# Moving the start addresses of the on-chip buffers by a few words in a two-block transformer kernel

### What does this kernel compute?

```python
def peer_ffn(h, w_q, sub_keys, u, v):
    q = (h @ w_q).astype(f32).reshape(bsz, s, PEER_HEADS, 2, PEER_DKEY // 2)
    scores = jnp.einsum('bshpd,hpnd->bshpn', q, sub_keys.astype(f32))
    ...
    expert = jnp.take_along_axis(cand_idx, pos, axis=-1)
    gates = jax.nn.softmax(top, axis=-1)
    ...
    def one_chunk(args):
        hc, ec, gc = args
        act = jax.nn.gelu(jnp.einsum('td,ted->te', hc, u[ec]).astype(f32), approximate=False)
        return jnp.einsum('te,ted->td', (gc * act).astype(v.dtype), v[ec])

def first_block(x, ...):
    for layer in range(DEPTH):            # DEPTH = 2
        ...
        y = hybrid_mixer(h, ...) if layer % 2 == 0 else mla_mixer(h, ...)
        x = x + g1 * y
        h = rmsnorm(x, norm_ffn[layer]) * (1.0 + sc2) + sh2
        x = x + g2 * peer_ffn(h, ...)
    return rmsnorm(x, final_norm)

def second_block(x, mem, ...):
    h = x
    for i in range(DEPTH):
        hn = rmsnorm_2(h, ln_mix[i])
        (aq, ak, av, hy, gq, gk, gv, go, glr, gates) = split_cols(hn @ w_in[i], IN_SPLITS)
        ...
        h = h + mixed @ w_out[i]
        h = h + memory_cross_attention(...)
        hn = rmsnorm_2(h, ln_mlp[i])
        h = h + jnp.square(jax.nn.relu(hn @ mlp_w1[i])) @ mlp_w2[i]
    return h
```

### What was edited?

Only addresses change. `uvr` gets 56 words more, and fillers of 16, 24 and 24 words stand ahead of `ht`, `high` and `hot` (the one ahead of `high` was 120 before; `high` itself grows by 24). The first words afterwards are `big` 0, `uvr` 32768, `xt` 41024, `ht` 43088, `high` 45160, `hot` 47256, `consts` 49312. Modulo 64 words (256 bytes), before and after: `uvr` 0 and 0, `xt` 8 and 0, `ht` 8 and 16, `high` 0 and 40, `hot` 0 and 24, `consts` 8 and 32. In `uvr`, the third slot of high expert weights moves by 8 words, the expert lists behind the experts by 64, and the high activations and scratch of the linears from 6152 to 6144 and from 4104 to 4096.

```diff
--- before.py
+++ after.py
@@ -162,11 +162,13 @@
         rest_r = sb("rest_split", NKEY * T - RING * RING_W, F32R)
         NORM_W = DC * T + 6 * T
         SPLIT_W = D_FF // P * T
-        uvr, uvr_r = two_views("uvr", UV_RING * UV_W + 8)
+        uvr, uvr_r = two_views("uvr", UV_RING * UV_W + 64)
         xt, xt_r = two_views("xt", DC * T)
+        sb("phase_of_low", 16)
         ht, ht_r = two_views("ht", DC * T)
-        sb("phase_of_high", 120)
-        high, high_r = two_views("high", 2 * D)
+        sb("phase_of_high", 24)
+        high, high_r = two_views("high", 2 * D + 24)
+        sb("phase_of_hot", 24)
         hot, hot_r = two_views("hot", 2 * 2 * GRP * P)
         sb("phase_of_consts", 8)
         consts, consts_r = two_views("consts_sb", sum(CONST_COLS.values()))
@@ -1223,7 +1225,7 @@
             z.o = parts(uvr[:, 4096:5120])
             z.t1, z.t2 = uvr[:, 5120:5376], uvr[:, 5376:5632]
             z.tmp = parts(uvr[:, 5632:6144])
-            z.h_high = parts(uvr_r[:, 6152:8200])
+            z.h_high = parts(uvr_r[:, 6144:8192])
 
             z.aq, z.ak = parts(at(0, 1024)), parts(at(1024, 1024))
             z.av = at(2048, 1024).rearrange("p (m n) -> p m n", m=TM)
@@ -2034,12 +2036,12 @@
             z.gates = [z.chosen[t][2] for t in range(TM)]
             z.sum = uvr[:, at:at + 8]
             z.by_token = uvr[:, at + 8:at + 8 + 3 * T].rearrange("p (w t) -> p w t", w=3)
-            assert at + 8 + 3 * T <= UV_RING * UV_W
+            assert at + 8 + 3 * T <= UV_RING * UV_W + 64
             return z
 
         PEER_TAIL = 88
         EXPERTS, HIGHS, PRODUCTS, HOTS, TILES = 5, 3, 4, 2, 3
-        AFTER_EXPERTS = 6 * D
+        AFTER_EXPERTS = 6 * D + 64
         zp = peer_places()
         chunks = big[:].rearrange("p (j t) -> p j t", t=T)
         by_token = zp.by_token
@@ -2056,7 +2058,7 @@
         sums = hot[:].rearrange("p (b n) -> p b n", n=512)
         sum_banks = (4, 6, 5, 7)
         LOW_PHASE = ((0,) * EXPERTS,) * DEPTH
-        HIGH_PHASE = ((0, 0, 0),) * DEPTH
+        HIGH_PHASE = ((0, 0, 8),) * DEPTH
 
         def high_places(L):
             h0, h1, h2 = HIGH_PHASE[L]
@@ -2568,7 +2570,7 @@
 
         def second_places():
             z, r = Z(), Scratch(True)
-            r.more = 6152
+            r.more = 6144
             z.sq, z.rs6 = r.mat(8), r.mat(6)
             z.rs = z.rs6[:, 0:4, :]
             after_norm = (r.at, r.more)
@@ -2579,7 +2581,7 @@
             after_f = (r.at, r.more)
             back = lambda to: rewind(r, to)
 
-            z.h1, z.h2, z.ang, z.turns, z.net = (uvr[:, 6152 + T * k:6152 + T * (k + 1)] for k in range(5))
+            z.h1, z.h2, z.ang, z.turns, z.net = (uvr[:, 6208 + T * k:6208 + T * (k + 1)] for k in range(5))
             z.P, z.Q, z.A = (r.get(2048).rearrange("p (m o n) -> p m o n", m=TM, o=2) for _ in range(3))
             halves = lambda v: [v[:, 0:512], v[:, 512:1024]]
             row = lambda m: big[:, SCR + after_norm[0] + 1024 * m:SCR + after_norm[0] + 1024 * m + 1024]
@@ -2597,7 +2599,7 @@
             pad_at = base + 4360
             z.pad = at(pad_at, 12 * 258).rearrange("p (c n) -> p c n", n=258)
             u_at = pad_at + 12 * 258
-            z.u0, z.u12 = parts(at(u_at, 1024)), parts(uvr[:, 6152:8200])
+            z.u0, z.u12 = parts(at(u_at, 1024)), parts(uvr[:, 6144:8192])
             z.u = [z.u0[:, c, :] for c in range(4)] + [z.u12[:, c, :] for c in range(8)]
             z.go = parts(at(u_at + 1024, 1024))
             assert u_at + 2048 <= SCR_N
@@ -2630,9 +2632,9 @@
             z.y_high = [split_at_(base + 1024 * k, 1024) for k in range(3)]
             z.y_low = [split_at_(after_norm[0] + 1024 * k, 1024) for k in range(3)]
             z.mix_high, z.mix_low = split_at_(base + 3072, 2048), split_at_(base + 5120, 2048)
-            z.mn, z.mn_low = parts(uvr[:, 6152:8200]), parts(uvr_r[:, 6152:8200])
-            z.mn_high, z.mem_rs = split_at_(SCR_N - 2168, 2048), z.rs6[:, 5:6, :]
-            assert base + 7168 <= SCR_N - 2168
+            z.mn, z.mn_low = parts(uvr[:, 6144:8192]), parts(uvr_r[:, 6144:8192])
+            z.mn_high, z.mem_rs = split_at_(SCR_N - 2048, 2048), z.rs6[:, 5:6, :]
+            assert base + 7168 <= SCR_N - 2048
             back(after_norm)
             z.xk, z.xq = r.mat(8), r.mat(8)
             z.xv = r.get(2048).rearrange("p (m n) -> p m n", m=TM)
@@ -2641,9 +2643,9 @@
             z.xst = r.get(8)
             back(after_norm)
             z.act_high, z.act_low = parts(r.split(D_FF // P * T)), parts(r.split(D_FF // P * T))
-            z.h_high = parts(uvr_r[:, 4104:4104 + DC * T])
-            z.relu = [parts(uvr[:, 6152 + i * 512:6152 + (i + 1) * 512]) for i in range(2)]
-            z.act = [parts(uvr[:, 7176 + i * 512:7176 + (i + 1) * 512]) for i in range(2)]
+            z.h_high = parts(uvr_r[:, 4096:4096 + DC * T])
+            z.relu = [parts(uvr[:, 6144 + i * 512:6144 + (i + 1) * 512]) for i in range(2)]
+            z.act = [parts(uvr[:, 7168 + i * 512:7168 + (i + 1) * 512]) for i in range(2)]
             first_at = r.at - 2 * (D_FF // P) * T
             z.act_pairs = rest_r[:, first_at:r.at].rearrange("p (w c n) -> p c w n", w=2, n=T)
             return z
```

### Where does the old version spend its time?

How to read it: one execution, slowest core, us unless ns; L and a number is a source line. 1 busy time by engine, 2 the same in 40 slices (tenths; PEclk the granted TensorE clock), 3 DMA queues, 4 the chain that set the end, 5 groups by cost and what they waited for, 6 DMA issues and landing times.

```text
span 3368.4 us, 56032 instructions
## 1 busy us (share of the span) xinstructions
PE 3247.8 (96%) x23252; PEld 2997.1 (89%) x23252; DVE 2115.9 (63%) x3187; ACT 1764.2 (52%) x2691; POOL 635.9 (19%) x260
## 2 busy tenths in 40 slices
PE   6999999999999889999999999999999999999999
PEld 6888999998888789999998886989999979899897
DVE  7755966657776557946655656575655456755554
ACT  4534556654454545566655555455456445555462
POOL 0001986650000005976620000000000000000000
PEclk8979999999999999999999999999999999999999
DMA  7533554458887434544455654423444733244355
GB/s 260 175 126 113 184 177 142 144 178 277 278 274 250 152 112 148 184 160 144 141 193 193 200 191 159 150 104 129 175 148 159 192 124 110 88 175 172 125 177 137
DMA packets 265519, 565.82 MB, mean 168 GB/s; under 512 B 15470, under 2 KB 94002, under 8 KB 264498
## 3 DMA queue, kind: packets, MB, share of 16 engines
q1 hardware_dynamic: 265268, 562.25, 49.5%
HBM read 561.16 MB, written 1.05 MB: 167 GB/s over the span
## 4 chain that ended last, share of the span: by engine, by line
PE 84%; DVE 7%; ACT 3%; DMA 2%; POOL 2%; issue 1%; SPq 0%; DVEq 0%; ACTq 0%
PE ps L403 8%; PE ps L405 8%; PE ps L404 8%; PE ps L2097 7%; PE ps L2098 7%; PE ps L2099 7%; PE ps L2181 7%; PE ps L2182 7%; PE ps L2183 7%; PE ps L2147 3%; PE ps L433 3%; POOL uvr_split L2504 2%; DVE ring_split L502 2%; PE ps L435 2%; PE ps L559 1%
## 5 line engine op out<-in xcount | busy, mean ns | idle before, releaser
L2504 POOL TENSOR_TENSOR uvr_split<-uvr,high_split 128x1024 fp32r<-128x1024 f32 x172 | 423.9, 2468 | 1007.8 <-ACT high_split L2228 1007.8
L2099 PE MATMUL ps<-consts_sb_split,uvr_split 128*128 128x256 f32 x2048 | 570.8, 279 | 0.0
L2228 ACT ACTIVATE high_split<-uvr 128x1024 fp32r<-128x1024 f32 x342 | 361.0, 1056 | 232.7 <-PE ps L2183 175.0
L405 PE MATMUL ps<-uvr_split,ring_split 128*128 128x256 f32 x1680 | 471.2, 281 | 0.0
L502 DVE TENSOR_TENSOR ring_split<-big,high_split 128x2048 fp32r<-128x2048 f32 x111 | 251.8, 2268 | 243.1 <-ACT high_split L494 242.2
L502 DVE TENSOR_TENSOR ring_split<-big,hot_split 128x2048 fp32r<-128x2048 f32 (+2 forms) x111 | 248.6, 2240 | 247.9 <-ACT hot_split L494 247.2
L2098 PE MATMUL ps<-ht_split,high_split 128*128 128x256 f32 x1440 | 403.6, 280 | 0.0
L2182 PE MATMUL ps<-uvr_split,hot_split 128*128 128x512 f32 x1024 | 398.4, 389 | 0.0
L2097 PE MATMUL ps<-consts_sb_split,high_split 128*128 128x256 f32 x1376 | 393.1, 286 | 3.1 <-ACT big L545 1.6
L2099 PEld LDWEIGHTS ps<-consts_sb_split,uvr_split 128*128 128x128 f32 x2048 | 384.9, 188 | 0.0
L405 PEld LDWEIGHTS ps<-uvr_split,ring_split 128*128 128x128 f32 x1680 | 317.6, 189 | 0.0
(11 more groups left out here) (498 smaller groups left out, 8358.3 us busy)
## 6 DMA issues: line engine op xcount, KB each, us to landing
uvr<-peer_uv SPq DMA_DIRECT2D x512, 512.0 KB, 3.6
big<-mlp_w SPq DMA_DIRECT2D x32, 2048.0 KB
big<-w_in SPq DMA_DIRECT2D x26, 2048.0 KB
uvr<-mod_w SPq DMA_DIRECT2D x62, 512.0 KB, 6.4
big<-peer_w_q SPq DMA_DIRECT2D x8, 2048.0 KB
big<-hy_w_in SPq DMA_DIRECT2D x6, 2048.0 KB
big<-mod_w SPq DMA_DIRECT2D x18, 512.0 KB, 5.1
big<-mod_w SPq DMA_DIRECT2D x8, 1024.0 KB
```

The source lines that it names most:

```text
L405: m = mm(out, wl, x_high[:, k, :], start=False, stop=en)
L2099: return mm(out, w_low, x_high, start=False, stop=stop, **kw)
L2504: GE.tensor_tensor(expert_low(L, j), expert(L, j), expert_high(L, j).bitcast(F32), ALU.subtract)\
```

### How long did it take before?

| | before |
|---|---|
| time, median of 3 runs | 3372.51 us (3370.16 to 3373.54) |
| the profiled execution's own time | 3370.16 us |
| its span | 3368.4 us |
| TensorE matmul busy | 3247.8 us (96%), 23252 matmuls |
| TensorE weight load busy | 2997.1 us (89%) |
| VectorE, ScalarE, GpSimd busy | 2115.9, 1764.2, 635.9 us |
| share of TensorE in the chain that ended last | 84% |
| granted TensorE clock, mean | 0.983 |

### What happened to the run time?

Run time went up by 0.67%.

The kernel became slower: 3393.02 us median (3391.43 to 3395.52) against 3371.34 us for the kernel before, run beside it, a ratio of 1.0067 (95% interval 1.005 to 1.0085), or 21.7 us. The profiled execution took 3391.95 us, its span is 3390.2 us.

The account below looks back on a forecast made before the run. The prediction took TensorE to bound the kernel, busy 3247.8 of 3368.4 us. It took 12 us for faster matmul steps and 2 us for waits off 3372.5 us, giving 3358 us, range 3305 to 3382 us.

Parts of the forecast that it names:

- only TensorE's pace could carry an effect: Whole kernel: no instruction, byte or wait changes, so only how fast one TensorE matmul follows another sets the end.
- The direction: Back-to-back split matmuls: 0.8 ns less on each of some 15,000, giving 12 us; faster had chance 0.48.
- 1.3 ns that come and go between experts of the u stage: U stage, 256-column steps: 117.7 ns in one expert, 116.4 in the next, laid to what the other engines do.
- The size of what can move: Each matmul step: some 7 ns are no column's time; removing all would give 105 us, thought impossible for an address.
- The way to the other side: Matching low weights and high activations cost one third of matmuls 3 ns each, 15 us, time 3388 us; slower 0.20.
- steps of the other engines that end a wait: Where another engine's step ends a wait: some 2 us less.

### Why was the prediction wrong?

**That only TensorE's pace could carry an effect: right.** The prediction said that the change adds no instruction or wait and acts, if at all, through how fast one matmul follows another. TensorE's busy time rose by 23.4 us, 3247.8 to 3271.2 us, and the time by 21.7 us, 3371.3 to 3393.0 us. VectorE's busy time moved by 0.8 us, ScalarE's by 4.5 us.

**The direction: wrong, and this is the step that failed.** The prediction took the part of a step that is no column's time as something that more spread-out start addresses could shorten, and put 0.8 ns less on each of 15,000 matmuls, 12 us in all, for 3358 us. Measured, the steps of the three large stages all became longer: by 3.7 ns in the v stage, 1.5 ns in the linears and 0.7 ns in the u stage. Only in the products with the MLP's second matrix did one become shorter, the one of 512 columns, from 234.4 to 230.5 ns over 510 steps. Nothing that it read in the trace of before said which way to go: the stages compared differ in their width as well as in their start addresses. The runs show that the layout before was the best or nearly the best tried in all three, and the change moved them away from it. The prediction also laid 1.3 ns that come and go between experts of the u stage to the other engines. No run shows that: in the linears of the kernel before, steps during which no instruction of another engine ran took 116.9 ns and the others 116.8 ns, and in the u stage one runs during every step.

**The main cause** (u stage and v stage are the two halves of the expert layers, over the u and the v weights) is that the stationary and moving operands of the split matmuls no longer start at the places, modulo 256 bytes, that they had. In the v stage (512 columns a matmul, the expert products stationary, the v weights moving) all operands started at 0. There 600 steps took 136.00 us before and 138.24 us after; with the high weights and the products put back to 0 and everything else left as changed they took 136.00 us again, and the time fell from 3393.0 to 3381.8 us. In the linears and the u stage (256 columns, the weights stationary, the activations moving) the activations lay 32 bytes off the weights. There 500 steps of the linears took 58.34 us before and 59.16 us after; with every start at the same place, 60.00 us. By stage the loss is some 11 us in the v stage, 8 in the linears and 4 in the u stage, less 1.6 us in which TensorE stands idle less.

**The size of what can move: about right in scale.** The prediction bounded the part of a step that is no column's time at 7 ns by comparing 117.7 and 226.2 ns. The kernel with all starts equal takes 120.0 ns for 256 columns and 226.7 ns for 512. The difference, 106.7 ns for 256 columns more, is one column per cycle of the 2.4 GHz level, and by that 13.3 ns are left on either. The 7 ns were too small, since the two stages compared did not have the same relative starts.

**The way to the other side was the better forecast, for half a reason.** It put 3 ns on the third of the matmuls in which low weights and high activations now start at equal places, 3388 us, which lay outside the prediction's own range of 3305 to 3382 us; the time was 3393 us. In the linears with high activations in `uvr` the step after that pass did rise most, from 116.9 to 119.1 ns, but the other two rose by 1.5 and 0.8 ns as well. Those 2.2 ns on some 1,700 steps are 3.7 of the 21.7 us, not the 15 us that it had; that its total came so near is luck. The v stage, where nothing of the kind happens, made the largest loss; no term of the prediction had it. That differing starts could hurt there was not considered.

**Alignment to a line as the cause: refuted.** With every start a multiple of 64 bytes, but different ones, the v stage took 230.6 ns and the kernel 3393.1 us, as with the change.

**Contention with the other engines or with DMA as the cause: refuted in the v stage and the linears.** The difference is there where nothing else on the core was under way. Steps of the v stage during which no VectorE, ScalarE or GpSimd instruction ran took 226.6 ns before (119 steps) and 230.8 ns after (114). Those during which, besides, no DMA packet was under way took 226.7 ns (27) and 230.6 ns (22). In the linears with activations in `uvr` steps with neither took 117.0 ns (470) and 118.3 ns (477), against 116.8 and 118.3 ns over all steps. With the products alone moved by 32 bytes, v steps without another engine took 233.3 ns (105), as over all steps. In the u stage an instruction of another engine runs during every step, so there it can't be separated; its steps without DMA went from 116.9 (536) to 118.2 ns (422).

The Trainium skill ("TensorE: Matmul & The Clock Gate", section "Step-by-step: what each phase is for") says that loading the next weights doesn't take read bandwidth from the running matmul, as each has its own read port. Measured here, moving the stationary operand alone by 32 bytes slowed 600 matmuls from 136.00 to 140.00 us, so the pace of the running matmuls does depend on where the stationary operand lies. Whether the two reads disturb each other, or the place alone counts, is not shown.

**Waits and the clock: small.** TensorE waited 1.4 us less for the weight splits of the linears and 1.5 us less for the products; with waits that grew, its idle time fell by 1.6 us, from 120.6 to 119.0 us. The prediction had 2 us less for steps of the other engines that end a wait. The size fits, but the reason doesn't: the waits shortened because TensorE came later, and ScalarE was busy 4.5 us longer. The clock was granted at half for 115.4 us in the trace before and 118.0 us in the one after, so it carries at most 1.3 us of the 21.8 us between the spans.

**What stays open.** The rule behind the pace isn't found, and starts modulo 256 bytes don't fix it alone. In the products with the MLP's second matrix 512- and 256-column matmuls alternate, and all their operands start at 0. The same 300 steps (150 pairs) of it, in the first and the second layer of the kernel before (the window in us, its length, then busy time and instructions of TensorE and its weight loads, VectorE, ScalarE and GpSimd, the granted clock, the DMA share and GB/s):

```profile
2629.33:2681.34 52.01, 52.01 (x302) 45.46 (x301) 23.51 (x16) 20.83 (x13) 0.00 (x0) 1.00 0.76 198
3271.51:3324.51 53.00, 53.00 (x303) 45.96 (x301) 23.52 (x16) 20.86 (x13) 0.00 (x0) 1.00 0.76 196
```

and in the kernel with only the activations moved, where the operands of this product start at 0 too:

```profile
2634.40:2686.40 52.00, 52.00 (x303) 45.85 (x302) 23.51 (x16) 20.84 (x13) 0.00 (x0) 1.00 0.76 198
3282.30:3334.30 52.00, 52.00 (x303) 45.85 (x302) 23.51 (x16) 20.84 (x13) 0.00 (x0) 1.00 0.77 198
```

A pair took 346.7 ns in the first layer and 353.3 ns in the second layer of one and the same kernel, 346.7 ns in both layers of the other, and 353.3 ns in both layers with every start at 0. Within a layer the pace held over these 150 pairs, while the weights went through all three ring slots and both of `hot` and `high`. So two paces are possible with the same starts modulo 256 bytes. The order in which `hot` and `high` take turns differs between the two layers, but it does so in the other kernel as well, where both layers keep one pace. Whether exact addresses or the way in which the stretch begins choose between the two paces is not shown. Nor is it shown whether, in the other stages, the distance between the operands counts or the place of each by itself, since no run moves all operands of a stage together. A layout that is good for both the v stage and the linears, which share `hot` and `high`, and better than the one before was not found among the seven tried.

### What carries over to other kernels?

Where matmuls run back to back, treat the start addresses of stationary and moving operands as part of the tuning: moving buffers by 32 to 160 bytes modulo 256 made a whole kernel 0.35 to 1.1% slower here with the same instructions. Don't carry a rule from one stage to the next. The 32-byte distance that made 256-column steps 3.3 ns faster (moving operands shifted) made 512-column steps slower, by 6.7 ns with the stationary operands shifted and by 4.4 ns with the high weights among the moving ones shifted, so measure each stage with starts equal and with starts 32 bytes apart before laying out buffers that both share. Read the pace from the distance between starts over hundreds of steps at full granted clock; lengths of single matmuls and the busy share hide it. Look at more than one stretch of a stage, since one kernel held two paces in the same product of its two layers, 346.7 and 353.3 ns a pair.

### What did the runs show of the hardware that was not expected?

- The pace depends on start addresses. For 512 columns, with stationary and moving operands at equal starts modulo 256 bytes, it is 226.7 ns, whether the other buffers move or not (v stage, three layouts, 136.00 us for 600 steps in each). With the stationary ones 32 bytes off it is 233.3 ns, with high weights alone 32 bytes off 231.1 ns, with all starts different 230.4 to 230.6 ns.
- For 256 columns (linears, three passes on each weight block) it is 116.7 ns with activations 32 bytes off the weights and 120.0 ns with every start at 0; other arrangements lie between, at 117.2 to 119.0 ns.
- The effect is steady: two layouts whose activations start at different places give the same time for 600 steps of the v stage to within 0.01 us (138.24 and 138.23 us; 136.00 us in the three with equal starts).
- A stream of back-to-back matmuls can keep either of two paces with the same starts modulo 256 bytes: 346.7 and 353.3 ns for a pair of 512 and 256 columns, each held over 150 pairs.
- The other engines' work hardly changes with the layout: in the v windows VectorE's busy time is 77.95 to 78.10 us and ScalarE's 68.14 to 68.44 us in all eight kernels.
